# Layer 0: cache loads in four parts, and the first queries in one program with the attention

**Trace summary.** One profiled execution on the slowest core, in us unless ns is written; L12 is line 12 of the kernel. 1 busy time (PEld: TensorE's weight loads), 2 busy tenths in 40 slices (PEclk: granted clock), 3 DMA queues, 4 the chain that ended last, 5 costly groups with the idle time before them and its releaser, 6 DMA issues.

```text
span 2018.5 us, 44139 instructions; the slowest of 8 cores (2004.0 to 2018.5 us)
## 1 busy us (share of the span) xinstructions
PE 1872.0 (93%) x15840; PEld 1043.9 (52%) x15840; DVE 783.3 (39%) x1598; ACT 850.1 (42%) x1267; POOL 690.6 (34%) x975
## 2 busy tenths in 40 slices
PE   3978889999989999999999988999999999999998
PEld 1556656666654444444444445666644444444443
DVE  3954444554446312121113445566654111211134
ACT  2646666666773311112123435666744112111233
POOL 3654444454441432425233401111103324243321
PEclk9989899999999999999999999999989999999999
DMA  9325656654568440504114673465575505022012
GB/s 207 63 45 96 108 99 111 112 101 84 101 130 135 79 78 1 84 1 61 28 47 70 80 103 59 81 97 88 107 124 100 83 1 84 1 35 50 1 73 105
DMA packets 243539, 157.05 MB, mean 78 GB/s; under 512 B 169728, under 2 KB 213248, under 8 KB 241152
## 3 DMA queue, kind: packets, MB, share of 16 engines
q0 software_dynamic: 61104, 75.83, 25.3%
q1 hardware_dynamic: 182224, 78.40, 17.6%
HBM read 166.82 MB, written 31.98 MB: 98 GB/s over the span
## 4 chain that ended last, share of the span: by engine, by line
PE 75%; DMA 7%; DVE 3%; ACT 3%; issue 3%; POOL 1%; SPq 1%; DVEq 0%; ACTq 0%; POOLq 0%
PE pss L1362 23%; PE pso L1344 23%; PE pss L1196 6%; PE pso L802 5%; PE pso L733 4%; PE pss L762 4%; PE pso L1070 3%; DMA av<-VST 3%; PE pso L1063 3%; DMA A<-xn 2%; PE pss L1117 2%; ACT PT L714 2%; ACT PT L1015 1%; PE pso L1149 1%; DMA KT<-K 1%
## 5 line engine op out<-in xcount | busy, mean ns | idle before, releaser
L1260 POOL TENSOR_TENSOR H<-RL 128x512 bf16<-128x512 f32 (+1 forms) x320 | 291.5, 913 | 613.2 <-ACT RL L1283 610.8
L1324 DVE TENSOR_TENSOR h<-pss,h 128x1024 f32<-128x1024 f32 x136 | 166.6, 1225 | 723.9 <-PE pss L1362 723.9
L1283 ACT ACTIVATE RL<-pso 128x512 f32<-128x512 f32 (+1 forms) x320 | 170.0, 533 | 639.0 <-PE pso L1344 622.9
L714 ACT ACTIVATE PT<-pss 128x1024 bf16<-128x1024 f32 (+2 forms) x312 | 287.4, 968 | 48.3 <-PE pss L762 27.7
L1344 PE MATMUL pso<-A,W1b 128*128 128x512 bf16 (+1 forms) x1280 | 238.9, 347 | 3.5 <-ACT RL L1283 3.5
L1344 PE MATMUL pso<-A,W1a 128*128 128x512 bf16 (+1 forms) x1280 | 238.2, 347 | 4.2 <-DVE h L1204 4.2
L1362 PE MATMUL pss<-W2a,H 128*128 128x512 bf16 x1088 | 238.1, 379 | 0.0
L1362 PE MATMUL pss<-W2b,H 128*128 128x512 bf16 x1088 | 237.8, 379 | 0.0
L802 PE MATMUL pso<-Vx,PT 128*128 128x129 bf16 x2176 | 181.0, 227 | 19.6 <-ACT OC L706 19.5
L733 PE MATMUL pso<-W,A 128*128 128x256 bf16 x1088 | 177.9, 285 | 15.3 <-DVE VST L649 13.2
L1015 ACT ACTIVATE PT<-pss 128x768 bf16<-128x768 f32 (+2 forms) x184 | 154.7, 865 | 72.8 <-DVE pss L944 27.6
(11 more groups left out here) (142 smaller groups left out, 2100.3 us busy)
## 6 DMA issues: line engine op xcount, KB each, us to landing
h<-x SPq DMA_DIRECT2D x17, 512.0 KB, 14.3
y<-ys SPq DMA_DIRECT2D x17, 512.0 KB, 2.6
CV<-cavx POOLq DMA_DIRECT2D x8, 1032.0 KB, 16.5
ak<-KST SPq DMA_DIRECT2D x64, 128.0 KB, 2.3
av<-VST SPq DMA_DIRECT2D x64, 128.0 KB, 2.8
CK<-cakt POOLq DMA_DIRECT2D x8, 1024.0 KB, 11.1
W1a<-w_ff POOLq DMA_DIRECT2D x16, 512.0 KB, 11.9
W2a<-w_ff POOLq DMA_DIRECT2D x16, 512.0 KB, 16.0
```

The costliest lines, as they stand in the source:

```text
L714: e.activation(out=PT[g % 3][:, :, 0:n], in_=PS_S[g % 2][:, :, 0:n], func=AF.Exp, scale=0.125).then_inc(*exp_done.up())
L1260: e.tensor_tensor(H1[i % 2][:, fc, 0:n], RL[fc % 2][:, 0:n], RL[fc % 2][:, 0:n], ALU.mult).then_inc(*h1_done.up())
L1283: e.activation(out=RL[fc % 2][:, 0:n], in_=obank(fc % 4)[:, 0:n], func=AF.Relu).then_inc(*relu_done.up())
L1324: e.tensor_tensor(h[:, t, :], PS_S[t % 2][:].rearrange("p a n -> p (a n)"), h[:, t, :], ALU.add).then_inc(*h_done.up())
```

**Starting point.**

- time, median of 3 runs: 2022.09 us (2021.11 to 2026.51)
- profiled execution, its own time: 2020.06 us
- its span on the slowest core (core 0): 2018.5 us
- spans of the 8 cores: 2004.0 to 2018.5 us
- busy TensorE / VectorE / ScalarE / GpSimd: 93% / 39% / 42% / 34% of the span
- `CK` load, 1024 KB, 8 times: median from issue to landing: 11.1 us
- `CV` load, 1032 KB, 8 times: median from issue to landing: 16.5 us
- `ak` / `av` store, 128 KB: median from issue to landing: 2.3 / 2.8 us

**Task.**

```python
def diff_weights(q, k, lam, mask):
    s = jnp.einsum("bqhcd,bkhcd->bhcqk", q, k).astype(jnp.float32) * (HEAD_DIM ** -0.5)
    if mask is not None:
        s = jnp.where(mask, s, NEG_INF)
    p = jax.nn.softmax(s, axis=-1)
    return p[:, :, 0] - lam * p[:, :, 1]
...
            hn = rmsnorm(h, g_attn[l])
            q, k, v = jnp.split(hn @ w_a_qkv[l], 3, axis=-1)
            q = rope(q.reshape(nb, ns, A_HEADS, 2, HEAD_DIM), pos)
            k = rope(k.reshape(nb, ns, A_HEADS, 2, HEAD_DIM), pos)
...
            if prompt:
                o = diff_attn_prompt(q, k, v, lam)
            else:
                past = cache_a_k.shape[2]
                k_all = jnp.concatenate(
                    [cache_a_k[l].reshape(nb, past, A_HEADS, 2, HEAD_DIM), k], axis=1)
                v_all = jnp.concatenate([cache_a_v[l], v], axis=1)
                o = diff_attn_full(q, k_all, v_all, lam)
```

**Patch.**

1. `phase_q0` no longer has a block of its own; it stands in the block of the attention, so that engines go from one to the other by semaphores alone. In its loop TensorE turns the queries of tiles 0 to 14; those of tiles 15 and 16 are turned between the key projections of the attention, after `fill(-5)` and `fill(-4)`. The two pairs of banks for the turns of rows and of queries change places, and `qr` and `lamb` move to other addresses. Three waits at the head of the attention stand for what the border between the blocks saw to.
2. The cache of a head is loaded in four parts, one for each sample stream, at steps 2, 8, 14 and 20 of the head; the matmuls wait for all four.

```diff
+        def turn_queries(e, t):
+            pt = obank(t % 2).bitcast(BF16)
+            e.wait_ge(qrot_done.sem, t + 1)
+            if t >= 2:
+                e.wait_ge(b_done.sem, t - 1)
+            for kc in range(8):
+                ins = e.transpose(pt[:, kc * 128:(kc + 1) * 128], qr[t % 2][:, kc * 128:(kc + 1) * 128], ident[:])
+            ins.then_inc(*qt_done.up())
...
-        def phase_q0(load_w, grow, xn, junk, Wq, tcq, tsq, qr, lamb, lamt):
+        def phase_q0(block, load_w, grow, xn, junk, Wq, tcq, tsq, qr, lamb, lamt):
...
-                    for t in range(NT + 3):
-                        if t < NT:
-                            turn_rows(t)
-                        if 1 <= t <= NT:
-                            project(t - 1)
-                        if t >= 3:
-                            turn_queries(t - 3)
+                for t in range(NT + 1):
+                    if t < NT:
+                        turn_rows(t)
+                    if t >= 1:
+                        project(t - 1)
+                    if t >= 3:
+                        turn_queries(e, t - 3)
...
-                def load_cache(u):
-                    if u:
+                def load_cache(u, x):
+
+                    if u and x == 0:
                         e.wait_ge(pv_done.sem, pv_done.at(A0_NS * u))
-                    e.dma_start(out=CK[:], in_=cakt_d[u]).then_inc(*ck_in[0].up())
-                    e.dma_start(out=CV[:], in_=cavx_d[u]).then_inc(*cv_in[0].up())
+                    e.dma_start(out=CK[:, x, :], in_=cakt_d[u][:, x, :]).then_inc(*ck_in[0].up())
+                    e.dma_start(out=CV[:, x, :, :], in_=cavx_d[u][:, x, :, :]).then_inc(*cv_in[0].up())
...
-                    if g == 2:
-                        load_cache(0)
-                    for f in A0_DONE[g - 1]:
-                        if f % 9 == 8 and f // 9 + 1 < 8:
-                            load_cache(f // 9 + 1)
+                    if 0 <= g < A0_G and g % A0_NS in (2, 8, 14, 20):
+                        load_cache(g // A0_NS, g % A0_NS // 6)
...
+                e.wait_ge(q_done.sem, q_done.at(0))
                 for i in range(2):
                     e.memset(S4[i][:], 1.0)
...
-                        e.wait_ge(ck_in[0].sem, ck_in[0].at(u + 1))
+                        e.wait_ge(ck_in[0].sem, ck_in[0].at(4 * u + 4))
...
-                        e.wait_ge(cv_in[0].sem, cv_in[0].at(u + 1))
+                        e.wait_ge(cv_in[0].sem, cv_in[0].at(4 * u + 4))
...
                 e.wait_ge(zero_done.sem, zero_done.at(3))
+                e.wait_ge(pat_in.sem, pat_in.at(0))
+                e.wait_ge(a_done.sem, a_done.at(0))
                 for g in range(-5, 0):
                     fill(g)
+                    if g < -3:
+
+                        turn_queries(e, g + 20)
+                e.wait_ge(qprod_done.sem, qprod_done.at(0))
+                e.wait_ge(b_done.sem, b_done.at(0))
                 scores(0)
                 scores(1)
...
-        qr = places("qr", 2, M_3 + 8192, 2048, [128, D], BF16)
+        qr = places("qr", 2, M_4 + 6656, 2048, [128, D], BF16)
...
-        phase_q0(load_w0, grow0, xn0, junk0, Wq, tcq, tsq, qr, lamb, lamt)
         with nc.Block() as block:
+            phase_q0(block, load_w0, grow0, xn0, junk0, Wq, tcq, tsq, qr, lamb, lamt)
             phase_a0(block, load_w0, KT0, Vx, PT, W0, CK0, CV0, OC, SQ, ON0, TC, TS, KST0, VST0, K16, Wo0)
```

More of the change, by code:

```diff
@@ L320, in pool_load_w @@
                 e.dma_start(out=dst[:, i * 2:(i + 1) * 2, :], in_=v[:, i * 2:(i + 1) * 2, :]).then_inc(*into.up())
-        def phase_q0(load_w, grow, xn, junk, Wq, tcq, tsq, qr, lamb, lamt):
-            r4 = "p (g c f) -> p g c f"
[L327 to L393, removed]
-                        if t < NT:
[L395 to L414, removed]
-                        if 1 <= t <= NT:
[L416 to L430, removed]
-                        for kc in range(8):
[L432 to L441, removed]
-                            for kc in range(8):
-                                ins = e.matmul(PS_S[t % 2][:, nh, :], A[:, kc, t * 128:(t + 1) * 128],
-                                               Wq[:, kc, nh * 512:(nh + 1) * 512], start=(kc == 0), stop=(kc == 7))
-                        ins.then_inc(*q_done.up())
-                    def turn_queries(t):
-                        pt = obank(2 + t % 2).bitcast(BF16)
-                        e.wait_ge(qrot_done.sem, qrot_done.at(t + 1))
-                        if t >= 2:
-                            e.wait_ge(b_done.sem, b_done.at(t - 1))
-                        for kc in range(8):
-                            ins = e.transpose(pt[:, kc * 128:(kc + 1) * 128], qr[t % 2][:, kc * 128:(kc + 1) * 128], ident[:])
-                        ins.then_inc(*qt_done.up())
-                    e.wait_ge(ident_in.sem, ident_in.at(1))
-                    for t in range(NT + 3):
-                        if t < NT:
-                            turn_rows(t)
-                        if 1 <= t <= NT:
-                            project(t - 1)
-                        if t >= 3:
-                            turn_queries(t - 3)
@@ new lines, in turn_queries, with _, load_x, norm @@
+        def turn_queries(e, t):
[7 more added lines that the diff above has]
+        def phase_q0(block, load_w, grow, xn, junk, Wq, tcq, tsq, qr, lamb, lamt):
+            r4 = "p (g c f) -> p g c f"
+            @block.sync
+            def _(e):
+                def load_x(t):
+                    e.dma_start(out=h[:, t, :], in_=x_d[t * 128:(t + 1) * 128, :]).then_inc(*x_in[t].up())
+                e.dma_start(out=lamb[:], in_=alam_d.partition_broadcast(128)).then_inc(*lamb_in.up())
+                load_x(0)
+                e.dma_start(out=grow[:], in_=g_attn_d[0].partition_broadcast(128)).then_inc(*grow_in.up())
+                load_x(1)
+                e.dma_start(out=cs[:], in_=cs_d).then_inc(*cs_in.up())
+                for t in range(2, NT):
+                    if t == 5:
+                        e.wait_ge(w_in[0].sem, w_in[0].at(4))
+                    load_x(t)
+                e.dma_start(out=gsubr[:], in_=asub_d.partition_broadcast(128)).then_inc(*gsub_in.up())
+            @block.gpsimd
+            def _(e):
+                e.dma_start(out=ident[:], in_=ident_d).then_inc(*ident_in.up())
+                pool_load_w(e, Wq, wqkv_d[:, 0:D], w_in[0])
+                e.dma_start(out=mkl[:], in_=mkl_d).then_inc(*pat_in.up())
+                e.dma_start(out=mkr[:], in_=mkr_d).then_inc(*pat_in.up())
+                e.wait_ge(w_in[0].sem, w_in[0].at(4))
+                load_w(e, 0)
+                load_w(e, 1)
+                for t in range(NT):
+                    tc, ts, dst = [x[t % 2][:].rearrange(r4, c=2, f=32) for x in (tcq, tsq, qr)]
+                    e.wait_ge(qprod_done.sem, qprod_done.at(2 * t + 2))
+                    if t >= 2:
+                        e.wait_ge(qt_done.sem, qt_done.at(t - 1))
+                    e.tensor_tensor(dst[:, :, 0, :], tc[:, :, 0, :], ts[:, :, 1, :], ALU.subtract)
+                    e.tensor_tensor(dst[:, :, 1, :], tc[:, :, 1, :], ts[:, :, 0, :], ALU.add).then_inc(*qrot_done.up())
+            @block.vector
+            def _(e):
+                def norm(t):
+                    dve_reciprocal(e, t)
+                    if t == 0:
+                        e.wait_ge(grow_in.sem, grow_in.at(1))
+                    if t >= 2:
+                        e.wait_ge(xt_done.sem, xt_done.at(t - 1))
+                    e.wait_ge(rstd_done.sem, rstd_done.at(t + 1))
+                    e.scalar_tensor_tensor(xn[t % 2][:], h[:, t, :], rstd[:, t:t + 1], grow[:], ALU.mult, ALU.mult).then_inc(*xn_done.up())
+                def products(t):
+                    cosb = cs[:, t, 0:32].unsqueeze(1).unsqueeze(1).broadcast_to([128, 16, 2, 32])
+                    sinb = cs[:, t, 32:64].unsqueeze(1).unsqueeze(1).broadcast_to([128, 16, 2, 32])
+                    src = PS_S[t % 2][:].rearrange("p a (g c f) -> p (a g) c f", c=2, f=32)
+                    e.wait_ge(q_done.sem, q_done.at(t + 1))
+                    if t >= 2:
+                        e.wait_ge(qrot_done.sem, qrot_done.at(t - 1))
+                    e.tensor_tensor(tcq[t % 2][:].rearrange(r4, c=2, f=32), src, cosb, ALU.mult).then_inc(*qprod_done.up())
+                    e.tensor_tensor(tsq[t % 2][:].rearrange(r4, c=2, f=32), src, sinb, ALU.mult).then_inc(*qprod_done.up())
+                e.memset(eps[:], EPS).then_inc(*eps_set.up())
+                e.wait_ge(lamb_in.sem, lamb_in.at(1))
+                e.tensor_tensor(lamt[:, 0:64], lamb[:, 0:64], lamb[:, 64:128], ALU.mult).then_inc(*lam_step.up())
+                e.tensor_tensor(lamt[:, 64:128], lamb[:, 128:192], lamb[:, 192:256], ALU.mult).then_inc(*lam_step.up())
+                e.wait_ge(lam_step.sem, lam_step.at(2))
+                e.reduce_sum(lams[:, 0:1], lamt[:, 0:64], AX.X).then_inc(*lam_step.up())
```

(64 more changed lines are left out.)

**After the run.** Run time went down by 0.99%.

The changed kernel took 2004.87 us (median of 8 runs) where the kernel before took 2025.0 us on the same chip: ratio 0.9901, 95% interval 0.9876 to 0.9926, about 20 us faster.

The account below looks back on a forecast made before the run. TensorE was taken to bound the kernel (93% of the span). Border 4, VST and KT waits 14, OC waits 3 and clock 4 sum to 25 us: 2022 - 25 = 1997 us, 8 in 10 between 1984 and 2011.

Parts of the forecast that it names:

- The border: Between the two programs before layer 0's attention: key projections start 5.1 us earlier, the last two turns take back about 1.5; 4 us gained.
- The waits for VST and KT: TensorE's waits at head starts in layer 0's attention, ending with late DMAs: 14 of 19.8 us go with quarter loads.
- The waits for OC: TensorE's waits at head starts in layer 0's attention, put down to short blocks there: 3 of 19.5 us go.
- The clock: TensorE's clock after disturbed head starts, 3.9 us lost in one head; part returns where stalls shrink, 4 us in all.
- The way to slower: Parts at steps 8, 14, 20 hold up key pairs or GpSimd's rotation, 1.5 us at 24 places: 2044 us; slower 0.04.

**Why the prediction was right, and where its size was off.**

The forecast was 1997 us, 25 us faster, with a range of 1984 to 2011 us; measured were 2004.87 against 2025.0 us, 20 us faster (ratio 0.9901, interval 0.9876 to 0.9926). Direction and mechanism were right, and the gain was forecast somewhat too large; the interval, 15 to 25 us, just reaches it. The forecast added up 4 us at the border between the two programs and 21 us in the attention of layer 0: 14 from TensorE's waits for the staged values (`VST`) and the transposed keys (`KT`), 3 from its waits for ScalarE to copy out a finished block (`OC`), and 4 from the clock.

The main cause of the gain is that the 2 MB cache load of a head no longer comes as one burst but in four parts with room between them. With the four parts alone, and the two programs kept apart, the kernel is already 15 us faster (ratio 0.9927, 0.9900 to 0.9954). With the two programs joined but the load whole at step 2 of the head, it is only 7 us faster (0.9966). The attention of layer 0, median of the 8 cores in one profile of each kernel, and TensorE's waits there (all but the first row with the two programs joined):

| cache load | attention, us | waits for VST and KT, us | TensorE idle, us | TensorE busy, us |
|---|---|---|---|---|
| whole, at the head's start (before) | 469.2 | 16.1 | 55.1 | 414.2 |
| whole, at step 2 | 464.4 | 17.6 | 52.0 | 411.7 |
| four small parts, all at step 2 | 460.6 | 11.4 | 49.9 | 411.6 |
| four parts by partition, steps 2, 8, 14, 20 | 452.4 | 1.2 | 45.1 | 407.0 |
| four parts by stream, the same steps (the change) | 449.4 | 1.1 | 41.8 | 407.7 |
| whole, at step 14 | 492.0 | 32.2 | 73.5 | 418.0 |

The path from the load to TensorE shows in the longest landings. `VST` is free for the next pair of tiles only when its store has landed; with a whole load at step 14 of the head, a store issued 1.5 us after the load landed 15.8 us later, VectorE waited 12.0 us for it, and TensorE 7.0 us for VectorE. The rows give the time from issue to landing of the stores of `VST` (least, median, longest, slowest core), first before, then after:

```profile
DMA to landing us min/median/max: 1.6/2.7/18.5
```

```profile
DMA to landing us min/median/max: 1.6/3.4/11.6
```

The median store became slower, 3.4 against 2.7 us, now that the cache loads stretch over more of the head; the longest became faster (15.4 to 18.5 us on the eight cores before, 9.0 to 14.5 after). The transposes into `KT` went the same way: longest 14.1 to 17.0 us before, 8.2 to 11.4 after. Each staging buffer is there twice, so a delay counts only beyond what the other buffer covers, and the waits went although the median store got slower: the long landings made them.

Point by point:

- **The border: 4 us forecast, 4.9 measured** (17.8 to 12.9 us from the last query projection to the first scores). The key projections were forecast to start some 0.7 us after VectorE's last query work and started 0.65 us after it. The last two turns of queries had their queries ready and cost only their own 1.06 and 0.61 us.
- **The waits for VST and KT: 14 of 19.8 us forecast.** On the median core 15.0 of 16.1 us went. That TensorE would hardly wait beside a quarter of the load at a time was right.
- **The waits for OC: 3 of 19.5 us forecast to go.** They fell from 20.2 to 17.8 us on the median core. They fell as much with the load whole at step 2 (17.8) or step 14 (17.5), so what went hangs on the load's leaving the very start of the head, and not on its being split. With seven of the eight cache loads left out they are still 18.1 us: the rest does not come from the loads. That it comes from the short blocks at a head's start, as the forecast had it, fits this, but no run shows it.
- **The clock: 4 us forecast.** For the same matmuls (some 5,685) TensorE is busy 407.7 us instead of 414.2, 6.5 less, while the granted clock in the attention rises from 0.95 to 0.97. In these profiles this term was too small. With the whole load at step 14 the clock goes the other way, 0.935 and 418.0 us busy.
- **What was sized too large is the attention's 21 us (14 + 3 + 4).** With the four parts alone the kernel gained 15 us, 9 to 20 by the interval. The step that fell short counted the waits that go as gained whole: in the profiles idle time fell by 13.3 us where the waits for VST, KT and OC lost 17.4, and with the four parts alone by 11.4 where they lost 15.5. In the changed kernel TensorE's waits for ScalarE's exponentials grew from 14.2 to 15.9 us and the idle time with no releaser in the profile from 3.0 to 5.4: part of a removed wait turned up at the next one. The clock gave 2.5 us more than its 4 and hid this in the profiles; the runs do not split the missing 5 us further.
- **How far the profiles bear.** In the one pair of profiles the border and the attention together gave 24.7 us (4.9 and 19.8), nearly the forecast 25, and the median core's span fell by 23.2. That pair shows more than the runs do. The profiled run of the changed kernel has the lowest median core of its six (1987.7 us; the others 1989.7 to 1995.6), and that of the kernel before (2010.9) lies high among 17 other runs of it, on two other chips (2005.5 to 2011.0, and one of 2019.3). Nor is it that the slowest core gains less than the median one. With the four parts alone the median core gained 13 us and the slowest 16, and with the parts cut by partition 17 and 19 (medians of several runs, each on one chip with its kernel before). The slowest core lay 5 to 15 us above the median before, too, and 9 to 16 after. Why the cores spread is open.
- **The way to slower, that parts at steps 8, 14 and 20 hold up pairs where nothing waited,** did not come about: the waits for VST and KT are 1.1 us in all. The danger was real in kind: a whole load at step 14 costs 43 us of attention against the four parts, and made the kernel 23 us slower than the kernel before.

Two other causes were tried. The place of the load at the head's very start explains at most 5 of the attention's 20 us: that is what the whole load gained when it moved to step 2 (469.2 to 464.4); in the kernel's time it is some 2 us, the 7 us that kernel gained less the border's 4.9. The length of the load's packets explains at most about 4: with short packets the same burst at step 2 took 460.6 us instead of 464.4, and the spread parts took 449.4 with short packets and 452.4 with long ones. These two differences are of the size by which cores differ and rest on one profile each, and in time the spread parts with short and with long packets cannot be told apart (ratios 0.9901 and 0.9906). The Trainium skill ("DMA: Bandwidth & Descriptors", section "Queues, rings and completion order") says that a DMA engine takes turns between its queues packet by packet, from which it would follow that shorter packets of the load let a store through sooner. The runs agree in kind: the longest landing of a `VST` store on each core was 10.2 to 13.8 us with the four small parts back to back and 13.8 to 17.1 with the whole load, both at step 2, though the small parts also took some 3 us longer to issue. But spreading the same long packets over four steps did far more, 464.4 to 452.4 us.

**What to carry to other kernels.**

A bulk load that nobody waits for can still set the pace through the small transfers in flight beside it: look in the chain of waits for a store or a transpose that takes 15 us instead of 3, and at what was issued just before it. Cut such a load into parts that the double buffers of the small transfers can cover, and put room between the parts; moving the load whole to a quieter-looking place can cost more, so look first at how close the small transfers lie there. When a gain is summed from waits, expect part of each to turn up at the next wait, and check the sum on several runs: one pair of profiles can be 5 us off.

**What the runs showed of the hardware that was not expected.**

- The place of one and the same 2 MB load moved the kernel by 30 us (2012.26 us at step 2, 2042.41 at step 14, on one chip), for the same landings of the load (median 15.0 and 15.1 us for `CV`).
- The same bytes took a larger share of the DMA engines' time when cut by stream: 0.73 in the attention on the median core, against 0.58 before and 0.675 with long packets; the time was no worse than with long packets all the same (ratio 0.9901 against 0.9906).
- TensorE's busy time is not a constant of the work: for some 5,685 matmuls it ran from 407.0 to 418.0 us between these kernels, in step with the idle time and the granted clock (0.975 to 0.935).
